# A token stage in three passes, with a seven-product up projection, in a one-core decoder step

## The chip, the core and the metric

The kernel runs on one NeuronCore of a Trainium2 chip. The metric is the device time of one execution in microseconds (us), from the first to the last instruction of the program on that core. The engines run side by side and wait for each other through semaphores: TensorE (PE; its weight loads are shown apart as PEld), VectorE (DVE), ScalarE (ACT), GpSimd (POOL) and SyncE (SP), whose queue issues transfers.

## What is computed

One layer of a hybrid decoder for a prompt of 2048 tokens and 8 x 4 sample tokens, 2080 in all, in 32-bit floats. After stick-breaking attention and a chunked MLP (both ahead of the part that the change touches) each token goes through

```python
hp = hp + mix_merge(o_sb, o_mlp, gn_sb, gn_mlp, w_out)       # two RMS norms, 1024 x 1024
y, conv_p = conv_ffn(rmsnorm(hp, norm_ffn_g), prefix, w_up, conv_w, conv_b, w_down)
hp = hp + y
hp = per_layer_embedding(hp, p, norm_ple_g, w_ple_gate, w_ple_proj)
# conv_ffn:
gate, up = split(hn @ w_up, 2)                # 1024 x 5632, D_FF = 2816
conv = conv_b + sum(conv_w[j] * gp[:, j:j + t] for j in range(3))   # causal, over tokens
y = (gelu(conv) * up) @ w_down                # 2816 x 1024
```

and a final RMS norm. Outputs are the normalised tokens, keys and values, and the last two gate rows of each sequence.

## The kernel before

The program has three phases: `project_mlp`, `attend` and `finish_tokens`. The change is in `finish_tokens`, with a few buffers that `attend` fills early (`join`).

`finish_tokens` takes the tokens in NB = 5 blocks of TB = 416, features on the 128 partitions and tokens along the row. A block goes through four parts before the next one begins: the output projection (8 slabs of weights, `out_products`), the up projection with convolution, gelu and gating (44 slabs, `up_pair`: two gate columns of 128 and two up columns), the down projection (24 slabs) and the per-layer embedding (12 slabs). All weights are read anew for each block. A slab is 1024 x 128 weights (512 KB), loaded by SP into one of four `raw` buffers.

Each product is exact to more than one rounded 32-bit pass: ScalarE casts a slab to the rounded form `w_hi` (`high`, L1802), VectorE makes the remainder `w_lo` (`low`, L1972), and the tokens are split in the same way into `x_hi` and `x_lo` or `f_hi` and `f_lo`. `split_product` (L58 to L60) then runs three matmuls of 128 x 128 weights on 416 columns: hi x hi, hi x lo, lo x hi. A slab is 8 x 3 = 24 matmuls into one of four PSUM banks `acc`.

In the up part VectorE scales the gate's sum by the inverse norm (`rs`), runs three convolution taps (L2092, L2095) over `gate` with two carried columns, ScalarE runs gelu (L1906), VectorE scales the up sum, multiplies, and splits the result. The gated rows of a block (22 x 128 features) stay in on-chip memory for its down projection. In the embedding part VectorE and ScalarE also prepare the next block's mix (`mix_scale`, `mix_high`, `mix_low`).

The order of work on every engine is the order in which its function issues it; engines are kept together by counting semaphores (`lo_split`, `slab_done`, `acc_free` and others). SP waits for a free `raw` buffer ahead of each slab. GpSimd has next to nothing to do in this phase.

## Time and profile before

| | us |
|---|---|
| median of 3 runs | 3101.62 (3099.98 to 3101.78) |
| span of the profiled execution, first to last instruction | 3100.2 |
| TensorE busy in it | 3043.5 |
| VectorE busy | 2028.5 |
| ScalarE busy | 1638.4 |
| GpSimd busy | 147.4 |

The profiled execution is one run; its own time is its span, and the page gives no other. TensorE's mean granted clock is 0.997 of full speed. Busy time of matmuls counts overlapping instructions once, and their ends are modelled, so starts are what to compare. The token stage runs from 1145 us to the end; one block takes 387 us.

### The profile page before, as it was taken

What the parts mean: (1) busy time and instruction counts of PE and PEld (TensorE: products, weight loads), DVE (VectorE), ACT (ScalarE), POOL (GpSimd) and SP (SyncE); (2) the same over time, 40 slices, a digit from 0 to 9 for tenths busy, and PEclk for the clock granted to TensorE, in tenths of its full rate; (3) what the DMA queues carried; (4) which work ended last, traced back from release to release, by engine and by line L of the source; (5) the groups of instructions that cost most, each with busy time, mean ns of one, the idle gap of its engine ahead of it and who ended that gap; (6) DMA issues with size and microseconds to landing.
All of it is one profiled execution on the core that took longest, in us unless ns stands there. A gap on an engine that the chain in (4) does not pass through costs nothing.

```text
span 3100.2 us, 51907 instructions
## 1 busy us (share of the span) xinstructions
PE 3043.5 (98%) x18572; PEld 2806.6 (91%) x18572; DVE 2028.5 (65%) x2725; ACT 1638.4 (53%) x2359; POOL 147.4 (5%) x277
## 2 busy tenths in 40 slices
PE   8999999899999999999999999999999999999998
PEld 6888888677778779999999999999999999999998
DVE  4222443779977987764777647776477764778745
ACT  5444311899999975543445434454354543545433
POOL 0000000222222200000000000000000000000000
PEclk9999999999999999999999999999999999999999
DMA  5324456766666655433544335443354433534332
GB/s 184 98 95 138 116 154 165 200 165 178 189 164 168 178 142 153 119 112 111 159 141 120 112 111 160 140 121 111 111 160 140 121 111 111 161 117 118 114 111 76
DMA packets 609905, 422.85 MB, mean 136 GB/s; under 512 B 40857, under 2 KB 566082, under 8 KB 609698
## 3 DMA queue, kind: packets, MB, share of 16 engines
q1 hardware_dynamic: 568676, 318.24, 36.1%
q0 software_dynamic: 20544, 67.19, 7.5%
q10 hardware_dynamic: 20512, 35.17, 3.2%
q8 instruction: 102, 1.67, 0.2%
q14 instruction: 71, 0.58, 0.1%
HBM read 367.26 MB, written 53.25 MB: 136 GB/s over the span
## 4 chain that ended last, share of the span: by engine, by line
PE 63%; DVE 0%; issue 0%; DVEq 0%; ACT 0%; ACTq 0%
PE pf_acc L60 21%; PE pf_acc L58 21%; PE pf_acc L59 20%; PE pf_ps_t L1710 1%; PE pf_ps_sum L1649 0%; PE pf_ps_sum L1658 0%; PE pf_ps_sum L1663 0%; PE pf_ps_t L1720 0%; PE pf_ps_t L1781 0%; DVE late_c L2056 0%; DVE late_ssum L1988 0%; DVEq L1586 0%; DVE late_u L1978 0%; DVE pf_h L2182 0%; ACT late_sq L1809 0%
## 5 line engine op out<-in xcount | busy, mean ns | idle before, releaser
L1802 ACT ACTIVATE late_w_hi<-ahead_raw 128x1024 fp32r<-128x1024 f32 x439 | 463.7, 1057 | 540.4 <-PE pf_acc L60 539.2
L60 PE MATMUL pf_acc<-pf_x_hi,late_w_lo 128*128 128x416 f32 x2080 | 734.1, 353 | 0.0
L58 PE MATMUL pf_acc<-pf_x_hi,late_w_hi 128*128 128x416 f32 x2080 | 733.1, 352 | 0.0
L59 PE MATMUL pf_acc<-pf_x_lo,late_w_hi 128*128 128x416 f32 x2080 | 726.0, 349 | 0.0
L1972 DVE TENSOR_TENSOR late_w_lo<-ahead_raw,late_w_hi 128x1024 fp32r<-128x1024 f32 x439 | 536.0, 1221 | 271.1 <-ACT late_w_hi L1802 270.3
L58 PE MATMUL pf_acc<-late_f_hi,late_w_hi 128*128 128x416 f32 x1280 | 453.3, 354 | 4.0 <-DVEq L2195 4.0
L60 PE MATMUL pf_acc<-late_f_hi,late_w_lo 128*128 128x416 f32 x1280 | 452.2, 353 | 0.0
L59 PE MATMUL pf_acc<-late_f_lo,late_w_hi 128*128 128x416 f32 x1280 | 447.6, 350 | 0.0
L59 PEld LDWEIGHTS pf_acc<-pf_x_lo,late_w_hi 128*128 128x128 f32 x2080 | 390.8, 188 | 8.0 <-issue 1.6
L58 PEld LDWEIGHTS pf_acc<-pf_x_hi,late_w_hi 128*128 128x128 f32 x2080 | 390.4, 188 | 3.7 <-issue 1.6
L60 PEld LDWEIGHTS pf_acc<-pf_x_hi,late_w_lo 128*128 128x128 f32 x2080 | 390.0, 187 | 2.3
L58 PE MATMUL proj_acc<-proj_w_hi,proj_x_hi 128*128 128x512 f32 x680 | 272.2, 400 | 6.8 <-DVE proj_w_lo L635 6.8
L1417 DVE TENSOR_TENSOR_SCAN at_rest<-at_rest 128x1151 f32<-128x1151 f32 (+7 forms) x64 | 223.0, 3484 | 78.1 <-ACT at_rest L1328 78.1
L60 PE MATMUL proj_acc<-proj_w_hi,proj_x_lo 128*128 128x512 f32 x680 | 266.2, 391 | 0.0
L59 PE MATMUL proj_acc<-proj_w_lo,proj_x_hi 128*128 128x512 f32 x680 | 266.0, 391 | 0.0
L58 PEld LDWEIGHTS pf_acc<-late_f_hi,late_w_hi 128*128 128x128 f32 x1280 | 240.7, 188 | 7.0 <-DVEq L2194 4.7
L59 PEld LDWEIGHTS pf_acc<-late_f_lo,late_w_hi 128*128 128x128 f32 x1280 | 241.1, 188 | 4.5 <-issue 0.6
L60 PEld LDWEIGHTS pf_acc<-late_f_hi,late_w_lo 128*128 128x128 f32 x1280 | 240.6, 188 | 1.6
L1326 ACT ACTIVATE at_beta<-at_ps_z,keep_sb_bias 128x768 f32<-128x768 f32 (+1 forms) x192 | 169.5, 883 | 11.1 <-PE at_ps_z L1182 3.6
L1188 PEld LDWEIGHTS at_ps_t<-keep_ident,at_rest 128*128 128x128 f32 x1088 | 116.5, 140 | 59.1 <-issue 50.5
L1328 ACT ACTIVATE at_rest<-at_ps_z,at_minus_bias 128x767 f32<-128x767 f32 (+2 forms) x192 | 169.0, 880 | 0.0
L1188 PE MATMUL at_ps_t<-keep_ident,at_rest 128*128 128x128 f32 x1088 | 159.3, 281 | 5.9 <-ACT at_kT L1316 3.1
(238 smaller groups left out, 4056.7 us busy)
## 6 DMA issues: line engine op xcount, KB each, us to landing
ahead_raw<-in_w_up_dram SPq DMA_DIRECT2D x220, 512.0 KB, 3.9
ahead_raw<-in_w_down_dram SPq DMA_DIRECT2D x80, 512.0 KB, 4.1
high_pages<-in_cache_k_dram POOLq DMA_DIRECT2D x128, 256.0 KB, 4.1
ahead_raw<-in_w_out_dram SPq DMA_DIRECT2D x40, 512.0 KB, 5.3
ahead_raw<-in_w_ple_gate_dram SPq DMA_DIRECT2D x40, 512.0 KB, 4.0
high_pages<-in_cache_v_dram POOLq DMA_DIRECT2D x64, 256.0 KB, 3.7
at_kT<-in_cache_v_dram POOLq DMA_DIRECT2D x64, 256.0 KB, 5.0
ahead_raw<-in_w_down_dram SPq DMA_DIRECT2D x40, 384.0 KB, 3.5
```

The source lines that it names most:

```text
L58: nc.tensor.matmul(out, stat_hi, mov_hi, start=first, stop=False)
L59: nc.tensor.matmul(out, stat_hi, mov_lo, start=False, stop=False)
L60: return nc.tensor.matmul(out, stat_lo, mov_hi, start=False, stop=last)
L1188: last = nc.tensor.transpose(bank[:, n % 4 * P:n % 4 * P + P], rest[s % 4][:, n * P:(n + 1) * P], keep["ident"][:, :])
L1326: nc.scalar.activation(beta[t % 3][:, c0:c0 + w], ps_z[at % 2][:, 0:w], ACT.Sigmoid, bias=bias[:, h:h + 1])
L1328: nc.scalar.activation(rest[t % 4][:, c0:c0 + w - skip], ps_z[at % 2][:, skip:w], ACT.Sigmoid, scale=-1.0, bias=minus_bias[:, h:h + 1]).th ...
L1417: nc.vector.tensor_tensor_scan(r, r, r, 1.0, ALU.mult, ALU.min).then_inc(product_done, 1)
L1710: done = nc.tensor.transpose(ps_t[n % NBANK_T][0:w, k * P:(k + 1) * P], h[:, 4 * half + k, tt * P:tt * P + w], keep["ident"][:, :])
L1802: nc.scalar.activation(w_hi[k % 4][:, :], raw[k % 4][:, :], ACT.Copy).then_inc(hi_split, 1)
L1972: nc.vector.tensor_tensor(w_lo[k % 4][:, :], raw[k % 4][:, :], f32(w_hi[k % 4][:, :]), ALU.subtract).then_inc(lo_split, 1)
```

## The change

The token stage becomes three passes over all tokens, with the tokens between them kept in memory as `H` (residual), `XN` (normalised) and `F` (gated rows).

- *Output pass*, five blocks of 416: output projection, residual, square sums (now added by GpSimd), and the normalised tokens, of which ScalarE makes the gain and GpSimd the product with the inverse norm. The block's tokens and the next block's mix are loaded and `H` and `XN` stored by SP.
- *Up pass*, three sets of 696 tokens (they overlap by 4), 22 steps each. In step g the 1024 x 256 weights of a gate and an up column are taken as four quarters of 512 x 128, the tokens as four quarters of 512 x 348, and seven products (`P1` to `P7`, each 4 x 3 matmuls of 348 columns) make what eight would. The four sums of weight quarters come from VectorE (`weight_sums`; GpSimd makes them for the first two steps), the four sums of token quarters from GpSimd, once a set. Products are added up partly in PSUM (`added_product`), partly by ScalarE (`keep_s1` and others copy a bank) and VectorE (`merge_c11`, `merge_c12`, `merge_up`). ScalarE does the first convolution tap, VectorE two. Gated rows go to `F`.
- *Down pass*, five blocks of 416: loads `F` and `H`, splits the gated rows (`f_high`, `f_lower`; for the next block during this block's embedding part), down projection, embedding, final norm.

All loops of this phase are written out. The early mix work of `attend` writes to other buffers (`mh`, `ml`, `wo_hi`, `wo_lo`); nothing else changes there. The core of the diff:

```diff
-SLABS, UNITS = 88, 76
...
-                up_pair(q4, u0, True)
-                with pe.Fori(1, NJ // 2) as jj:
-                    up_pair(q4 + jj, u0 + 4 * jj)
...
+NS, TH, NG = 3, 348, 66
+TS, HALF_K, SAMPLE = 2 * TH, 4, 32
+STARTS = (0, 692, 1384)
...
+PRODUCTS = ("P1", "P5", "P2", "P4", "P6", "P3", "P7")
+OPERANDS = ("B11", "T1", "B21", "T4", "T2", "B22", "T3")
+CHUNKS = ((0, 6), (6, 12), (12, 18), (18, 22))
...
+sequence = []
+for g in range(NG):
+    sequence.append((g, "P1"))
+    if g > 1:
+        sequence.append((g - 1, "P7"))
+    sequence += [(g, p) for p in ("P5", "P2", "P4")]
+    if g == 1:
+        sequence.append((0, "P7"))
+    sequence += [(g, "P6"), (g, "P3")]
+sequence.append((NG - 1, "P7"))
...
+            def load_mix(b):
+                need(sp, mix_lo, 8 * (b - 1))
...
+                sp.dma_start(mix[b % 2][:, :, :], MIXT[:, :, block(b)]).then_inc(mix_loaded, 16)
...
+            def load_x(b):
+                need(sp, xn_stored, 16 * (b - 1))
+                sp.dma_start(x[b % 2][:, :, :], XT[:, :, block(b)]).then_inc(x_in[b % 2], 16)
...
+            def store_h(b):
+                sp.wait_ge(res_done, 8 * b + 8)
+                sp.dma_start(H[:, :, block(b)], x[b % 2][:, :, :]).then_inc(h_stored, 16)
...
+            def store_xn(b):
+                sp.wait_ge(xn_made, 8 * b + 8)
+                sp.dma_start(XN[:, :, block(b)], x[b % 2][:, :, :]).then_inc(xn_stored, 16)
...
+            def load_staged(s):
+                need(sp, op_low, 7 * s)
+                sp.wait_ge(xn_stored, 16 * (2, 4, 5)[s])
...
+            def load_pair(g):
...
+                    sp.wait_ge(multiplied, after[g - 2, "P4"])
...
+            def store_f(g):
+                sp.wait_ge(f_made, g + 1)
...
+                    if n < SLABS_OUT:
+                        load_slab(n)
+                    if mt == 0 and b:
+                        store_h(b - 1)
+                        if b + 1 < NB:
+                            load_mix(b + 1)
...
+                    if mt == 3 and b:
+                        store_xn(b - 1)
+                        if b + 1 < NB:
+                            load_x(b + 1)
...
+                    if mt == 5 and b == 2:
+                        load_staged(0)
...
+            def add_square(b, mt):
+                pool.wait_ge(sq_made, 8 * b + mt + 1)
...
+                nc.gpsimd.tensor_tensor(ssum_a[:, :], ssum_a[:, :], sq_a[mt % 2][:, :], ALU.add).then_inc(sq_added, 1)
...
+            def normalise(b):
+                pool.wait_ge(rs_made, b + 1)
+                for kt in range(8):
+                    pool.wait_ge(hg_made, 8 * b + kt + 1)
+                    nc.gpsimd.tensor_tensor(x[b % 2][:, kt, :], x[b % 2][:, kt, :], rs_a[:, :], ALU.mult).then_inc(xn_made, 1)
...
+                pool.wait_ge(staged_in, 64 * (s + 1))
+                nc.gpsimd.tensor_tensor(t("T1"), t("B12"), t("B11"), ALU.subtract).then_inc(t_made, 1)
...
+            def out_block(b):
+                for mt in range(8):
+                    take_out(b, mt)
+                    out_part(b, mt, range(8))
+                    if mt == 0:
+                        mean_square_out(b - 1)
+                    if mt == 3 and b + 1 < NB:
...
+                if p == "P1":
+                    pe.wait_ge(w_low, 4 * g + 1)
+                    need(pe, s3_kept, g - 1)
...
+                if p == "P7":
+                    pe.wait_ge(s2_kept, g + 1)
...
+                if p in ("P6", "P3", "P7"):
+                    for kt in range(HALF_K):
+                        last = added_product(bank[:, 0:TH], tile_of(hi, kt), tile_of(lo, kt), op_hi[n][:, kt, :], op_lo[n][:, kt, :])
...
+            for g, p in sequence:
+                multiply(g, p)
...
+            def gained(b, rows):
...
+                act.wait_ge(h_stored, 16 * (b + 1))
+                for kt in rows:
+                    nc.scalar.activation(x[b % 2][:, kt, :], x[b % 2][:, kt, :], ACT.Copy, scale=col(G_FFN + kt)).then_inc(hg_made, 1)
...
+            def mix_square(b):
+                act.wait_ge(mix_loaded, 16 * (b + 1))
...
+            def op_high(s, i):
...
+                nc.scalar.activation(op_hi[n][:, :, :], staged[n][:, :, :], ACT.Copy).then_inc(op_cast, 1)
...
+            def keep_part(g, p, out, bank, kept, merged):
...
+                nc.scalar.activation(out[:, :], bank[g % 2][:, 0:TH], ACT.Copy).then_inc(kept, 1)
...
+            def first_tap(g):
+                j, w = g % NJ, WP if sampled(g) else TS
...
+            for g in range(NG + 1):
+                if g:
+                    first_tap(g - 1)
+                if g == 1:
+                    op_high(0, 6)
+                if g and next_set(g - 1):
+                    op_high(g // NJ, 5)
+                if g < NG:
+                    keep_s1(g)
+                if g == 0:
+                    op_high(0, 4)
+                    root_out(NB - 1)
+                if g < NG and next_set(g):
+                    op_high(g // NJ + 1, 0)
+                if g + 1 < NG:
+                    cast_a12(g + 1)
...
+            def op_lower(s, i):
...
+                nc.vector.tensor_tensor(op_lo[n][:, :, :], staged[n][:, :, :], f32(op_hi[n][:, :, :]), ALU.subtract).then_inc(op_low, 1)
...
+            def weight_sums(g):
+                e = g % 2
+                a11, a12, a21, a22 = (quarter(pair[e], n) for n in range(4))
+                dve.wait_ge(pair_in[e], 32 * (g // 2 + 1))
+                dve.wait_ge(multiplied, after[g - 2, "P6"])
+                nc.vector.tensor_tensor(quarter(s12[e], 0), a21, a22, ALU.add).then_inc(s_made, 1)
+                dve.wait_ge(multiplied, after[g - 2, "P7"])
+                nc.vector.tensor_tensor(quarter(s43[e], 1), a11, a21, ALU.subtract).then_inc(s_made, 1)
+                dve.wait_ge(s_made, 4 * g + 1)
+                nc.vector.tensor_tensor(quarter(s12[e], 1), quarter(s12[e], 0), a11, ALU.subtract).then_inc(s_made, 1)
+                dve.wait_ge(s_made, 4 * g + 3)
+                nc.vector.tensor_tensor(quarter(s43[e], 0), a12, quarter(s12[e], 1), ALU.subtract).then_inc(s_made, 1)
...
+            def merge_c11(g):
+                dve.wait_ge(multiplied, after[g, "P2"])
+                dve.wait_ge(s1_kept, g + 1)
+                nc.vector.tensor_tensor(gate[:, 2:TH + 2], bank_b[g % 2][:, 0:TH], s1[:, :], ALU.add).then_inc(c11_made, 1)
...
+                nc.vector.tensor_tensor(up[e][:, 0:TH], bank_d[e][:, 0:TH], s3[:, :], ALU.add).then_inc(c21_made, 1)
+                nc.vector.tensor_tensor(up[e][:, TH:TS], s3[:, :], s5[:, :], ALU.add).then_inc(c22_made, 1)
...
+            def f_lower(b, pr):
+                k = chunk_of(pr)
...
+            for g in range(NG + 1):
+                if g:
+                    merge_c12(g - 1)
+                    taps(g - 1)
+                if g and next_set(g - 1):
+                    op_lower(g // NJ, 4)
+                    op_lower(g // NJ, 5)
+                if g < NG and next_set(g):
+                    op_lower(g // NJ + 1, 0)
+                if g == 1:
+                    op_lower(0, 6)
+                if g:
+                    merge_up(g - 1)
+                if g and next_set(g - 1):
+                    op_lower(g // NJ, 6)
+                if 0 < g < NG - 1:
+                    weight_sums(g + 1)
+                if g + 1 < NG:
+                    low_a12(g + 1)
+                    low_s12(g + 1)
+                if g < NG and next_set(g):
+                    op_lower(g // NJ + 1, 1)
+                if g:
+                    gated(g - 1)
+                if g < NG:
+                    merge_c11(g)
+                if g < NG and next_set(g):
+                    op_lower(g // NJ + 1, 2)
+                if g + 1 < NG:
+                    low_a22(g + 1)
+                    low_s43(g + 1)
+                if g < NG and next_set(g):
+                    op_lower(g // NJ + 1, 3)
+                if g == NG - 1:
...
```

## Rows read from the trace of the kernel before

**Rows 1.** The page, busy us (share of the span) x instructions.
```profile
PE 3043.5 (98%) x18572; PEld 2806.6 (91%) x18572; DVE 2028.5 (65%) x2725; ACT 1638.4 (53%) x2359; POOL 147.4 (5%) x277
```

**Rows 2.** Windows of one block: out, up, down, embedding, next out.
```profile
core 0: us, PE busy (x) PEld busy (x) DVE busy (x) ACT busy (x) POOL busy (x), PEclk, DMA share, GB/s
1145.00:1184.00 39.00, 38.99 (x212) 38.25 (x213) 29.77 (x40) 19.50 (x28) 0.00 (x0) 0.96 0.72 208
1184.00:1384.00 200.00, 200.00 (x1059) 197.85 (x1058) 146.45 (x243) 99.25 (x112) 0.00 (x0) 1.00 0.42 123
1384.00:1485.00 101.00, 101.00 (x535) 99.75 (x534) 46.94 (x52) 36.87 (x46) 0.00 (x0) 1.00 0.39 112
1485.00:1532.00 47.00, 47.00 (x254) 46.13 (x253) 39.28 (x55) 25.94 (x39) 0.00 (x0) 1.00 0.54 163
```

**Rows 3.** TensorE in order of time: start us, us, line, shape, [idle before].
```profile
199.64 0.39 PE L59 MATMUL proj_acc<-proj_w_lo,proj_x_hi 128*128 128x512 f32 x1
...
201.22 0.39 PE L60 MATMUL proj_acc<-proj_w_hi,proj_x_lo 128*128 128x512 f32 x1
...
553.72 0.28 PE L1158 MATMUL at_ps_z<-front_k_hi,front_q 128*128 128x256 f32 x1
553.84 0.28 PE L1159 MATMUL at_ps_z<-front_k_lo,front_q 128*128 128x256 f32 x1
...
1145.01 0.51 PE L58 MATMUL pf_acc<-late_f_hi,late_w_hi 128*128 128x416 f32 x1 [4.02 <-DVEq L2195]
...
1148.44 0.44 PE L59 MATMUL pf_acc<-late_f_lo,late_w_hi 128*128 128x416 f32 x1
```

**Rows 4.** Pieces of the chain of waits: start us, us, what.
```profile
1189.26 0.70 PE pf_ps_sum L1649 x2
...
1447.22 0.70 PE pf_ps_sum L1663 x2
```

**Rows 5.** VectorE in order of time.
```profile
1515.32 1.22 DVE L1972 TENSOR_TENSOR late_w_lo<-ahead_raw,late_w_hi 128x1024 fp32r<-128x1024 f32 x1
1516.46 0.58 DVE L1988 TENSOR_TENSOR late_ssum<-late_ssum,late_sq 128x416 f32<-128x416 f32 x1
1516.96 0.58 DVE L1978 TENSOR_TENSOR late_c<-pf_acc,late_rs 128x416 f32<-128x416 f32 x1
...
1624.45 1.45 DVE L2095 SCALAR_TENSOR_TENSOR late_c<-late_gate,keep_cols,late_c 128x416 f32<-128x416 f32 x2 [0.15 <-DVE late_c L2092]
```

**Rows 6.** Groups by shape: count, busy us, mean ns, idle before.
```profile
L1972 DVE TENSOR_TENSOR late_w_lo<-ahead_raw,late_w_hi 128x1024 fp32r<-128x1024 f32 x439 | 536.0, 1221 | 271.1 <-ACT late_w_hi L1802 270.3
...
L2095 DVE SCALAR_TENSOR_TENSOR late_c<-late_gate,keep_cols,late_c 128x416 f32<-128x416 f32 x176 | 114.6, 651 | 24.7 <-DVE late_c L2092 12.5 <-DVE late_c L2095 0.6
...
L1906 ACT ACTIVATE late_c<-late_c,keep_cols 128x416 f32<-128x416 f32 x110 | 70.9, 644 | 143.9 <-DVE late_c L2095 143.2
...
L2014 DVE RECIPROCAL late_rs<-late_rs 128x416 f32<-128x416 f32 x10 | 27.5, 2753 | 11.7 <-ACT late_rs L1813 11.7
...
L1476 DVE TENSOR_TENSOR at_beta_s<-at_beta_s 128x512 f32<-128x512 f32 x30 | 20.6, 688 | 1.3
```

**Rows 7.** A large load: KB each, us from issue to landing.
```profile
ahead_mix<-XT ACTq DMA_DIRECT2D x5, 1664.0 KB, 10.0
```

**Rows 8.** GpSimd's groups.
```profile
L302 POOL TENSOR_SCALAR_AFFINE_SELECT pa_ws<-pa_ws 128x1024 f32<-128x1024 f32 x1 | 5.9, 5945 | 11.7 <-DMA pa_bs_raw<-in_b_spatial_dram 11.7
...
L737 POOL TENSOR_SCALAR_AFFINE_SELECT join_oT<-join_oT 128x128 f32<-128x128 f32 x1 | 0.3, 294 | 0.1
```

**Rows 9.** VectorE's waits in the up part, 1184 to 1384: us, times, longest.
```profile
DVE late_gate L1981 <- PE pf_acc L60: 28.0, 20, 1.7
```

**Rows 10.** Weight loads ahead of 256-column matmuls, in order of time.
```profile
552.11 0.19 PEld L1159 LDWEIGHTS at_ps_z<-front_k_lo,front_q 128*128 128x128 f32 x1
552.23 0.19 PEld L1158 LDWEIGHTS at_ps_z<-front_k_hi,front_q 128*128 128x128 f32 x1
```

More of the change, by code:

```diff
@@ L1062, in slot_use @@
                 return ("sum", last_g, last_k) if last_part else ("key", last_g, last_k, last_bi)
-        squares, MIX_AT = [join[n][i] for i in range(2) for n in ("c", "u")], 2
+        squares = join["squares"]
         with nc.Block() as block:
@@ L1790, in _ @@
+                for g, p in sequence:
+                    multiply(g, p)
+                    if (g, p) == (0, "P5"):
+                        mean_square_out(NB - 1)
+                for b in range(NB):
+                    down(b)
+                    ple(b)
                 token_mean_square(NB - 1)
@@ new lines, in _ @@
+                for pr in range(4, 11):
+                    f_high(0, pr)
+                for b in range(NB):
+                    last = b == NB - 1
+                    for mt in range(8):
+                        n = SLABS * b + 3 * mt
+                        high(n + 4)
+                        if b and mt == 0:
+                            token_root(b - 1)
+                        high(n + 5)
+                        if b and mt == 0:
+                            for k in range(4):
+                                way_out(b - 1, k)
+                        residual(b, mt)
+                        if b and mt < 2:
+                            way_out(b - 1, 4 + 2 * mt)
+                            way_out(b - 1, 5 + 2 * mt)
+                        if last and mt >= 2:
+                            rows_copy(mt - 2)
+                    root(b)
@@ L1937, in other_acts @@
+                            square(b, 1, 2 * q + e, h_ready, 8 * b + 2 * q + e + 1)
+                        if not last and q < 3:
+                            f_high(b + 1, 3 * q + 2)
                         if q == 3:
[L1938 to L1945 removed]
@@ new lines, in inverse_out, with mix_add @@
+                def inverse_out(b):
+                    dve.wait_ge(root_made, b + 1)
+                    nc.vector.reciprocal(rs_a[:, :], rs_a[:, :]).then_inc(rs_made, 1)
+                def mix_add(b):
+                    for kt in range(1, 4):
+                        dve.wait_ge(mix_sq, 4 * (b - 1) + kt + 1)
+                        if kt > 1:
+                            dve.wait_ge(mix_added, 3 * (b - 1) + kt - 1)
+                        nc.vector.tensor_tensor(squares[0][:, 0:TB], squares[0][:, 0:TB], squares[kt][:, 0:TB], ALU.add).then_inc(mix_added, 1)
@@ new lines, in taps @@
+                def taps(g):
+                    j, base = g % NJ, conv_steps(g)
+                    dve.wait_ge(tap_made, g + 1)
+                    w, per = (WP, 2) if sampled(g) else (TS, 1)
+                    for tap in (1, 2):
+                        weight = col(CONV_W0 + NJ * tap + j)
+                        if tap == 2:
+                            dve.wait_ge(conv_step, base + 1)
+                        nc.vector.scalar_tensor_tensor(cv[:, 0:w], gate[:, tap:tap + w], weight, cv[:, 0:w], ALU.mult, ALU.add).then_inc(conv_step, 1)
+                        if sampled(g):
+                            own = cv[:, WP:TS].rearrange("p (b t) -> p b t", b=8)
+                            if tap == 2:
+                                dve.wait_ge(conv_step, base + 2)
+                            nc.vector.scalar_tensor_tensor(own, gate_s[:, :, tap:tap + 4], weight, own, ALU.mult, ALU.add).then_inc(conv_step, 1)
+                    if sampled(g):
+                        dve.wait_ge(c12_made, g + 1)
+                        copy(last_rows[:, j, 0:2], gate[:, WP:WP + 2])
+                        done = copy(last_rows[:, j, 2:18].rearrange("p (b w) -> p b w", w=2), gate_s[:, :, 4:6])
+                        if g == NG - 1:
+                            done.then_inc(rows_kept, 1)
@@ L2201, in _ @@
+                low_out(2)
+                mix_inverse(0)
                 mix_scale(0, 0)
-                low(0, 3)
+                low_out(3)
                 for kt in range(1, 4):
@@ L2252, in program @@
+        join["wo_lo"] = [place(nc, f"wo_lo{n}", 39808 + 1024 * n, [P, 1024], F32R) for n in range(4)]
+        join["rs_sb"] = place(nc, "rs_sb", 44736, [P, 416])
+        join["squares"] = [place(nc, f"square{n}", 46880 + BANK * n, [P, BANK]) for n in range(4)]
         with ExitStack() as early:
```

1371 lines of the change are left out of this document (862 added, 509 removed).

## Prediction

> **What bounds the kernel now.** I read the page's busy shares first: TensorE 98%, VectorE 65% [rows 1]. A share over the whole span hides stages, so next the windows of one 416-token block of the token stage, 1145 to 1572 us: in all four parts (output projection, up projection with its convolution, down projection, per-layer embedding) TensorE is busy throughout, while VectorE has 146 of 200 us in the up part and 39 of 47 in the embedding part [rows 2]. TensorE's instructions in order of time show its one real wait in this stage, 4.02 us ahead of the first matmul [rows 3]. So the price of a matmul decides. Between two pieces of the chain of waits, the sum after the first up slab (1189.26) and the sum after the fifth down column (1447.22), lie 43 slabs of 24 matmuls and 5 x 66, 1362 in all: (257.96 - 0.70)/1362 = 0.1889 us per matmul of 416 columns [rows 4]. The up part is 5 x 44 x 24 = 5280 of them, 997.4 us.
>
> **What the change removes.** Seven half-size products take the place of eight: 66 steps (3 token sets x 22 column pairs) of 7 products of 4 x 3 matmuls, 5544 matmuls of 348 columns. What does a 348-column matmul cost? The trace has none, so bounds from its neighbours: two of 256 columns start 0.12 us apart, and eight of 512 columns run from 199.64 to 201.22, 0.2257 apart [rows 3]. A line from 256 to 416 gives 0.12 + 0.0689 x 92/160 = 0.1596; a price in proportion to columns 0.158; the slope from 416 to 512 carried downwards 0.1628. I take 0.1596, the line between the two nearest rows: 884.8 us, 13.4 us a step, **112.6 us gained**; the bounds give 121 and 95. The other products of the stage keep their number and width.
>
> **Can VectorE feed it?** A step gives VectorE 15 instructions. Back to back, a 1024-column subtraction takes 1.14 us to the next start and a 416-column one 0.50 [rows 5], so a column costs 1.05 ns; the three-operand form (0.651 at 416) costs some 0.07 more [rows 6]. Hence 348 columns 0.43, 512 columns 0.60, 696 columns 0.79 (three-operand 0.86), 1392 columns 1.53. A step: the merges with a PSUM operand and the two halves of the up branch 4 x 0.43 = 1.72; two taps 1.72; the four weight sums 4 x 0.60 = 2.40; low parts 3 x 1.14 + 0.60 = 4.02; the gating product 0.79; two places where an instruction needs its predecessor, 0.15 each as between taps now [rows 5]: 10.95 us. One wait comes in the line: the second merge of the gate, then ScalarE's first tap (696 columns; 0.644 at 416 [rows 6], so about 0.9), then VectorE's taps. That leaves VectorE idle some 1.1 us: 12.05 us against 13.4. In the last set, with sample tokens apart, about 1.0 more, 13.05. If each instruction cost its full duration (688 ns for 512, 1221 for 1024 [rows 6]), 0.08 more each, it would be 13.3. I take start to start, as the rows show it for just such runs. Order agrees: VectorE can end a merge of the up branch only after P7 of the step before, the second product in TensorE's order, at 3.8 + 0.8 us; from there to its last low part is 8.7 us, 13.3, while the next P1 needs only the first low part, done at about 9. TensorE so has 4.3 us ahead of VectorE. ScalarE has four kept parts, four casts, a tap and a gelu, about 7.5 us of 13.4. So the gain stands in the steps, but VectorE's cover is 1.3 us a step.
>
> **What it adds.** (a) *Output stage in its own pass.* It now loads tokens and mix and stores residual and normalised tokens: four transfers of 1.70 MB a block beside eight slabs of 0.52, 11.0 MB in 192 x 0.1889 = 36.3 us, 303 GB/s. The nearest row, the present output part, shows 208 GB/s at a busy share of 0.72, so 289 GB/s when full [rows 2]. SP issues in order: in a block, slab, residual store and the next mix go out some 3 us in, so mix lands at 3 + 3.9/0.289 + 2 = 18.5 us (a lone 1.70 MB load takes 10.0 now [rows 7]). ScalarE is queued behind it: four squares, root of the block before; on VectorE a reciprocal, a residual, a low part, three adds: about 27 us. TensorE wants the mix sum after the fourth slab, at 18.2. So about 9 us in each of three blocks, and about 5 in the first, whose slabs stand behind two 1.70 MB loads: 32 us; bounds 8 (all transfers in time, the same order) and 70 (next paragraph). After its 4.02 us idle TensorE ran ten matmuls from 1145.01 to 1148.44, 0.343 apart instead of 0.189, granted clock 0.96 over that window, so at 1.2 instead of 2.4 GHz at first [rows 2, 3]: 1.5 us lost. Four such waits, 6 us.
>
> (b) *GpSimd* gets 15 additions or products of 416 columns a block. It has no such row now. Its one select of 128 columns took 0.294 us, in proportion 0.95; its select of 1024 columns 5.945, in proportion 2.4 [rows 8]; below, nothing less than VectorE's 0.50. I take 0.95, the row nearest in width, as 14 us of 36 hide behind TensorE. At 2.4 they are 36 us of 36, the normalised tokens come 12 us later and ScalarE's squares with them: some 10 us more in four blocks. The Trainium skill (GPSIMD Engine Reference, section 3.1, Elementwise) measures 4497 ns for 2048 columns with two inputs; by that 416 cost an estimated 0.91 us, and the sum would not move. The Trainium skill's same page (GPSIMD Engine Reference, section 1, Specifications) says that GpSimd shares its memory ports with VectorE when that has two inputs in SBUF; no row here has both at work so, and this speaks for the upper end.
>
> (c) *Into the steps.* Operands of set 0 need four remainders of 1392 columns and a reciprocal of 2.75 us (6.1 + 2.75 [rows 6]) behind the last residuals, and P7 of step 0 waits for the last block's normalised tokens to be stored. About 8 us; bounds 4 and 18.
>
> (d) *Two changes of set*: seven remainders, 10.7 us of VectorE, against 4.3 us ahead and 2 x 1.36 spare: 3.7 us each, 7; bounds 2 and 20.
>
> (e) *Into the down pass*: the last six pairs of gated rows come back from memory behind their own store: 6; bounds 2 and 12. The remainders of the next block's gated rows (11 of 0.94 us) replace mix work of 12 instructions (about 6.6 us) in the embedding part, where VectorE has 8 us free [rows 2]: nothing, hidden by TensorE's 45 us; without that cover 4 us in each of four blocks.
>
> The weight loads themselves (1 MB a step, 0.36 MB stored) are 105 GB/s against 123 now: nothing.
>
> **Sum.** 3100.2 - 112.6 + 32 + 6 + 8 + 7 + 6 = 3046.6. The profiled span is 1.4 us under the median 3101.62 of the runs; I add that: **3048**.
>
> **Rivals.**
> 1. *VectorE sets the step* (the other side). For it: 12.05 of 13.4 is thin, full durations give 13.3, and the last set has more. Against it: VectorE shows overlap of instructions now and waits for TensorE 28 us in an up part [rows 9]. It decides from 66 x T + 59 = 997.4, T = 14.2 us. With full durations and one more hand-over of 0.9 that is 14.2, and 15.2 in the last set: 44 x 14.2 + 22 x 15.2 = 959, 3100.2 + 959 + 59 - 997.4 + 1.4 = 3122.
> 2. *The output pass is bound by GpSimd and the transfers*: loss there 70 instead of 32, 3086. For it: 303 GB/s against 289. Against: block 4 has no mix, and slabs run three ahead.
> 3. *Its transfers are hidden anyway*: 8 instead of 38 in (a), 3018. Against: the mix sum stands in TensorE's order.
> 4. *Weight loads set the pace, so narrower matmuls gain nothing*: 5544 x 0.1889 = 1047, 3211. For it: weight loads are busy 197.85 of 200 us in the up part [rows 2], 188 ns each. The Trainium skill (Perfetto Trace Analysis, "Identifying the Most-Contended Engine") takes this share as the measure of TensorE's headroom, and by it there is none. Against: where 256 columns are streamed, two loads of 0.19 us start 0.12 apart [rows 10]; the 188 are not the distance between loads.
>
> **Numbers.** Forecast as summed 0.64 (own range 3018 to 3085); rival 1 0.13, rival 2 0.10, rival 3 0.09, rival 4 0.04. 0.2% of 3101.6 is 6 us, about what this measurement can tell from no change. Faster: forecast, rivals 2 and 3, 0.82; same 0.03 and slower 0.15, from rivals 1 and 4 and the edge of 2. Range 3003 (rival 3 with the gain of 121) to 3105 (rival 1 begun), leaving out some 0.15 in all, most of it above.
>
> **What would show it.** Matmuls of 348 columns about 0.16 apart, steps of 13.4 us with TensorE waiting nowhere but at set changes; if VectorE bounds, TensorE waits there for low parts in each step. In the output pass one wait of 5 to 10 us a block before the mix sum; DMA share near 0.9. Two gaps at set changes, one of some us before the first down column. GpSimd's additions near 1 us. I am wrong if steps are longer than 14 us, if the 348-column distance stays at 0.19, or if the output pass costs over 250 us instead of 215.

## The result and the profile after

The changed kernel takes 3119.22 us (median of 4 runs, 3115.10 to 3120.49) against 3101.36 for the kernel before on the same chip: a ratio of 1.0056, 95% interval 1.0041 to 1.0070. It is 0.56% slower, 71 us above the forecast of 3048 and outside the range. Its profiled execution has a span of 3118.6 us, 18.4 more than before.

The page has TensorE at 95% where it was 98 [rows 1], and GpSimd at twice its time:

```profile
PE 2962.7 (95%) x18836; PEld 2722.0 (87%) x18836; DVE 2099.5 (67%) x2498; ACT 1651.8 (53%) x2564; POOL 307.4 (10%) x372
```

The windows of the new passes answer to those of one block [rows 2]. Output pass, into the steps, set 0, change of set, set 1, change, set 2, into the down pass:

```profile
core 0: us, PE busy (x) PEld busy (x) DVE busy (x) ACT busy (x) POOL busy (x), PEclk, DMA share, GB/s
1144.00:1399.00 255.00, 204.66 (x998) 193.65 (x998) 156.68 (x158) 107.69 (x172) 101.00 (x70) 0.90 0.67 209
1399.00:1500.00 101.00, 71.94 (x403) 68.75 (x403) 76.64 (x70) 44.49 (x64) 43.94 (x23) 0.89 0.40 125
1500.00:1740.00 240.00, 239.80 (x1496) 239.52 (x1496) 204.60 (x270) 131.19 (x186) 0.00 (x0) 0.99 0.34 102
1740.00:1810.00 70.00, 62.61 (x379) 61.07 (x378) 65.18 (x75) 31.98 (x48) 15.36 (x4) 0.98 0.45 139
1810.00:2040.00 230.00, 229.80 (x1446) 229.51 (x1445) 196.15 (x261) 123.96 (x175) 0.00 (x0) 1.00 0.36 106
2040.00:2060.00 20.00, 16.32 (x90) 15.49 (x89) 17.65 (x25) 11.70 (x17) 0.00 (x0) 0.91 0.25 71
2060.00:2330.00 270.00, 270.00 (x1700) 270.00 (x1699) 234.57 (x429) 143.69 (x224) 0.00 (x0) 1.00 0.38 114
2330.00:2360.00 30.00, 19.67 (x92) 18.62 (x91) 19.28 (x27) 13.90 (x19) 0.00 (x0) 0.79 0.58 191
```

Inside a set TensorE hardly waits, 0.4 us in the three long windows: 1700 matmuls in 270 us are 0.159 each. The time goes at the seams: 50 of 255 us idle in the output pass and 29 of 101 behind it, at granted clocks of 0.90 and 0.89.

TensorE's waits in the output pass (total us, times, longest), of which the prediction had neither the second nor the third:

```profile
PE pf_ps_sum L1963 <- DVE late_square L2512: 36.0, 4, 15.1
PE pf_acc L58 <- DVE late_ml L2528: 7.3, 1, 7.3
PE pf_ps_sum L1958 <- POOL late_ssum_a L1870: 5.5, 4, 1.5
PE pf_acc L58 <- DVEq L2681: 3.7, 1, 3.7
```

The last, 3.7 us, stands in the kernel before too, as 4.02 us [rows 3].

**Where the time is.** Three stretches add up.

- Output pass: its first product starts at 1144.61 and its last ends at 1399.06 (the first of the steps starts at 1406.26 after 7.20 idle), 254.4 us. 960 matmuls at 0.1889 and eight sums over features at 0.70 [rows 4], which stood in other parts before, are 181.3 and 5.6, so 67.5 are lost.
- Up pass: it ends at 2336.71, where the first down product follows without a wait: 937.7 us against 997.4 before. 66 steps of 13.35 (below) are 881.1 and the ninth sum 0.7, so 55.9 are lost.
- The rest, to 3118.6, is 781.9. Before it was 3100.2 - 1145.0 - 181.3 - 997.4 = 776.5, without the nine sums 770.2, so 11.7 are lost. TensorE waits 10.3 us there for gated rows, inside the first down column:

```profile
2336.71 0.36 PE L58 MATMUL pf_acc<-late_f_hi,late_w_hi 128*128 128x416 f32 x1
...
2347.42 0.69 PE L58 MATMUL pf_acc<-late_f_hi,late_w_hi 128*128 128x416 f32 x1 [6.00 <-DVE late_f_lo L2637]
...
2355.83 0.71 PE L58 MATMUL pf_acc<-late_f_hi,late_w_hi 128*128 128x416 f32 x1 [4.33 <-DVE late_f_lo L2637]
```

Against before: (254.4 - 181.3) + (937.7 - 997.4) + (781.9 - 776.5) = 18.8. The first product starts 0.4 us earlier than before, so the spans differ by 18.4.

### The profile page after: what moved, and what is told of

Its sections match the earlier page's. It is cut to its first block, busy times and chain, and to the rows that moved or that the text cites. A ratio compares the mean times of both kernels' runs of the same rounds, so it can differ in the third digit from the quotient of the medians.

```text
span 3118.6 us, 49252 instructions
## 1 busy us (share of the span) xinstructions
PE 2962.7 (95%) x18836; PEld 2722.0 (87%) x18836; DVE 2099.5 (67%) x2498; ACT 1651.8 (53%) x2564; POOL 307.4 (10%) x372
## 4 chain that ended last, share of the span: by engine, by line
PE 50%; DVE 7%; DMA 2%; issue 2%; ACT 1%; POOL 1%; SPq 0%; DVEq 0%; ACTq 0%; POOLq 0%
PE pf_acc L58 10%; PE pf_acc L60 10%; PE pf_acc L59 10%; PE pf_ps_t L58 2%; PE pf_ps_t L60 2%; PE pf_ps_t L59 2%; PE pf_acc L1991 2%; PE pf_acc L1992 2%; PE pf_acc L1993 2%; PE pf_ps_t L1991 2%; PE pf_ps_t L1992 2%; PE pf_ps_t L1993 2%; DMA late_mix<-MIXT 1%; DVE late_wo_lo L2495 1%; DVE late_mix L2517 1%
## 5 line engine op out<-in xcount | busy, mean ns | idle before, releaser
L2291 ACT ACTIVATE late_w_hi<-late_raw_d 128x1024 fp32r<-128x1024 f32 x180 | 173.3, 963 | 355.8 <-PE pf_acc L60 326.2
L58 PE MATMUL pf_acc<-late_f_hi,late_w_hi 128*128 128x416 f32 x960 | 340.3, 354 | 10.3 <-DVE late_f_lo L2637 10.3
L2631 DVE TENSOR_TENSOR late_w_lo<-late_raw_d,late_w_hi 128x1024 fp32r<-128x1024 f32 x180 | 198.9, 1105 | 220.6 <-ACT late_w_hi L2291 220.0
L60 PE MATMUL pf_acc<-late_f_hi,late_w_lo 128*128 128x416 f32 x960 | 340.2, 354 | 0.0
L2597 DVE SCALAR_TENSOR_TENSOR late_cv<-late_gate,keep_cols,late_cv 128x696 f32<-128x696 f32 (+1 forms) x132 | 132.6, 1004 | 71.6 <-ACT late_cv L2273 44.1
L2557 DVE TENSOR_TENSOR late_lo_s<-late_s,late_hi_s 128x1024 fp32r<-128x1024 f32 x132 | 169.8, 1286 | 0.0
L1316 ACT ACTIVATE at_aT<-at_ps_t 128x512 f32<-128x512 f32 (+1 forms) x320 | 159.6, 551 | 7.1 <-PE at_ps_t L1188 6.8
L1424 DVE TENSOR_TENSOR at_rest<-at_rest,at_beta 128x2176 f32<-128x2176 f32 x64 | 155.2, 2424 | 2.0
L58 PEld LDWEIGHTS proj_acc<-proj_w_hi,proj_x_hi 128*128 128x128 f32 x680 | 128.4, 189 | 32.1 <-issue 7.1
L60 PEld LDWEIGHTS proj_acc<-proj_w_hi,proj_x_lo 128*128 128x128 f32 x680 | 128.3, 189 | 27.8
```

The source lines that it names most:

```text
L58: nc.tensor.matmul(out, stat_hi, mov_hi, start=first, stop=False)
L60: return nc.tensor.matmul(out, stat_lo, mov_hi, start=False, stop=last)
L1316: nc.scalar.activation(out, src, ACT.Copy).then_inc(emptied_by(key), 1)
L1424: nc.vector.tensor_tensor(rest[s % 4][:, :], rest[s % 4][:, :], beta[s % 3][:, :], ALU.mult).then_inc(a_done, 1)
L2291: nc.scalar.activation(w_hi[n % 4][:, 0:w], raw[n % 4][:, 0:w], ACT.Copy).then_inc(high_made, 1)
L2557: nc.vector.tensor_tensor(out, of, f32(hi), ALU.subtract).then_inc(w_low, 1)
```

## Experiments

Each was timed in turn with the kernel before on one chip; the ratio is to that. Differences of some 6 us and less between two of the kernels (e2, e3, e7, e10, e11, e13, e14) lie within overlapping intervals: there the waits in the traces carry the reading, and the time only has to agree.

| run | on top of | us | ratio (95%) |
|---|---|---|---|
| e1 mix loaded a block earlier | changed | 3100.6 | 1.0000 (0.9991 to 1.0009) |
| e2 token sums of set 0 on VectorE | changed | 3114.1 | 1.0042 (1.0028 to 1.0056) |
| e3 first weight sums elsewhere | changed | 3114.1 | 1.0043 (1.0029 to 1.0056) |
| e4 last store in halves | changed | 3109.8 | 1.0032 (1.0020 to 1.0043) |
| e5 all four | changed | 3083.9 | 0.9946 (0.9932 to 0.9960) |
| e6 loads spread, adds earlier | e5 | 3070.3 | 0.9897 (0.9882 to 0.9912) |
| e7 sums, last normalising on VectorE | e6 | 3065.4 | 0.9885 (0.9870 to 0.9900) |
| e10 one more normalising on VectorE | e7 | 3063.8 | 0.9883 (0.9867 to 0.9898) |
| e11 mix sum a column earlier | e10 | 3058.3 | 0.9861 (0.9846 to 0.9876) |
| e13 last block's order | e11 | 3055.2 | 0.9852 (0.9836 to 0.9869) |
| e14 token sums back on GpSimd | e11 | 3060.6 | 0.9868 (0.9852 to 0.9885) |
| e8 four more additions a step | changed | 3254.7 | 1.0494 (1.0480 to 1.0509) |
| e12 two more additions a step | changed | 3157.3 | 1.0183 (1.0169 to 1.0197) |
| e9 short taps and gating | changed | 3106.1 | 1.0015 (1.0006 to 1.0024) |

### The seams, one edit each

The chain of waits of the changed kernel, from a late load to half-speed products in block 1:

```profile
1198.72 13.14 DMA late_mix<-MIXT
...
1212.34 1.41 ACT late_square L2178 x3
...
1214.28 2.75 DVE late_rs_a L2505
...
1220.58 1.28 DVE late_square L2512
...
1221.91 1.76 PE pf_ps_sum L1963 x2
1223.66 0.35 PE pf_acc L58
...
1227.48 0.35 PE pf_acc L60
...
1228.67 0.19 PE pf_acc L59
```

It is the chain of part (a): load, ScalarE's squares, VectorE's reciprocal ahead of its adds, TensorE. Behind it twelve products stand 0.35 apart, at 1.2 instead of 2.4 GHz, before the distance is 0.19 again.

**e1.**

```diff
-                            if b + 1 < NB:
-                                load_mix(b + 1)
...
+                        if mt == 4 and b + 2 < NB:
+                            sp.wait_ge(mix_sq, 4 * (b + 1))
+                            load_mix(b + 2)
```

> The mix of block b + 2 is loaded after the slab of column 4 of block b, instead of that of block b + 1 behind the residual store of block b; nothing else changes. Theory A (a serial chain from a late load: store, mix load, squares, mix sum): the waits for the mix sum in blocks 1, 2 and 3 (9.02, 8.08 and 15.05 us) fall below 1 us each, the half-speed clock behind them goes too; some 32 us of waits and 10 of clock, 45 us less than the changed kernel's 3119 (30 to 60 less). Theory D (the pass is bound by the bytes it moves): the same waits come back at slabs, residuals or the mix itself, less than 10 us gained, DMA share near 0.9.

18.6 us less. TensorE's waits in its output pass:

```profile
PE pf_ps_sum L1964 <- DVE late_square L2513: 17.3, 4, 8.5
PE pf_acc L58 <- DVE late_ml L2529: 8.2, 1, 8.2
```

Blocks 1 and 2 wait 2.46 us where they waited 9.02 and 8.08. Block 3 still waits 8.5: there the mix is in time, but ScalarE waits 8.93 us (at 1298.43) for a slab that is queued behind the mix and the four loads of staged tokens, and the DMA engines are busy all the while (share 1.00 from 1270 to 1296, 330 GB/s). So A holds in blocks 1 and 2, with 2.46 us left where it said under 1, and was over-sized: 18.6 us instead of 30 to 60. D, a pass bound by its bytes, is seen in this one stretch; for the whole pass the later versions rule it out.

**e2.** The four subtractions move from `operands(0)` on GpSimd in block 3 to VectorE in block 4:

```diff
-                        if b == 3 and mt == 5:
-                            operands(0)
...
+                        if not more and mt < 4:
+                            operand(("T1", "T2", "T3", "T4")[mt])
```

> The four token sums of set 0 (1392 columns each) are made by VectorE in block 4, where it has no mix work, instead of by GpSimd in block 3. Theory B (GpSimd's two-input work slows VectorE beside it): the four scalings of the mix in block 3, 12.32 us now, go back to about 2.4, the wait of 7.33 us for a low part in block 3 goes, with its half-speed clock: 11 us less than 3119 (6 to 16 less). Rival (VectorE is late in block 3 only because the mix is): the scalings stay above 8 us and the time within 4 us.

5.1 us less, where 6 to 16 were expected. In the changed kernel VectorE's four scalings stand beside GpSimd's subtractions; VectorE, then GpSimd, in order of time:

```profile
1342.20 12.32 DVE L2517 SCALAR_TENSOR_TENSOR late_mix<-late_mix,keep_cols,late_rs_sb 128x416 f32<-128x416 f32 x4
```
```profile
1340.41 3.21 POOL L1884 TENSOR_TENSOR late_staged_T<-late_staged_T,late_staged_B 128x1392 f32<-128x1392 f32 x1
1343.70 3.41 POOL L1886 TENSOR_TENSOR late_staged_T<-late_staged_B,late_staged_T 128x1392 f32<-128x1392 f32 x1
```

And in e2, with GpSimd idle:

```profile
1343.01 2.34 DVE L2515 SCALAR_TENSOR_TENSOR late_mix<-late_mix,keep_cols,late_rs_sb 128x416 f32<-128x416 f32 x4
```

12.32 against 2.34 us for the same four instructions, equally late in both: the rival falls, and the 7.33 us wait is gone. The output pass is 9.7 us shorter; only half of that came through, since the wait ahead of P1 of step 0 rose from 7.20 to 11.23.

**e3 and e4.** The chain into the steps in the changed kernel:

```profile
1384.89 3.18 POOL late_x L1876 x3
1388.09 7.13 DMA XN<-late_x
...
1395.36 2.45 POOL late_s L1899
...
1420.14 2.75 DVE late_rs_a L2505
1422.96 14.26 POOL late_x L1876 x8
1437.24 7.13 DMA XN<-late_x
1444.46 1.62 DVE late_lo_T L2539
1446.13 0.66 PE pf_acc L1991
```

Twice GpSimd's normalising and a store of 7.13 us stand ahead of work that needs only the memory: `s12_0` lies over block 3's tokens (`x1`), `lo_T3` over block 4's (`x0`).

```diff
+        s12_first, s43_first = at("s12_first", 46656, [P, 1024]), at("s43_first", 47680, [P, 1024])
...
-                        pool.wait_ge(xn_stored, 16 * (NB - 1))
+                        pool.wait_ge(mix_sum, NB - 1)
```

> The changed kernel, with the weight sums of step 0 first made where the squares of the mix lay, free by then, not over the tokens of block 3, whose store they wait for. Theory A (a shared piece of memory): GpSimd starts these sums before the store ends at 1395 us, the waits of 7.20, 1.73 and 1.53 us ahead of the first products fall to some 2 in all, about 9 us less than 3119 (5 to 13 less). Rival (GpSimd and ScalarE are late with what else stands ahead of the sums): the wait ahead of P1 of step 0 stays above 6 us, under 3 us gained; in the kernel with all four edits together it was 7.72.

```diff
+                    if b == NB - 1:
+                        for half, done in ((0, xn_half), (1, xn_stored)):
+                            sp.wait_ge(xn_made, 8 * b + 4 * half + 4)
...
-                        dve.wait_ge(xn_stored, 16 * NB)
+                        dve.wait_ge(xn_half, 16)
```

> The last block's normalised tokens are stored in two halves, and the low part of T3, which lies over the first half, waits for that half alone. Theory A (a shared piece of memory ties the first step's P7 to the store): the wait of 11.70 us ahead of P7 of step 0 falls to about 3, 8 us less than 3119 (4 to 11 less). Rival (GpSimd's eight products, 14.26 us, set it, whatever the store does): the wait stays above 8 us, under 4 us gained.

e3 (run after e5): 5.2 us less, the wait ahead of P1 3.73 us instead of 7.20; the two behind it, 1.74 and 1.54, stay, so A's "some 2 in all" was not reached. e4: 9.4 us less, the wait ahead of P7 4.31 instead of 11.70. In both traces the output pass, which neither edit touches, is 2 us shorter too (252.4 and 252.5), so the shared places cost nearer the 3.5 and 7.4 us by which the waits fell: at P7 what A said, at P1 less than half of it.

**e5.**

> The three edits of the kernels beside it, and a fourth: the weight sums of step 0 are first made where the squares of the mix lay, free by then, not over the tokens of block 3, whose store they wait for. If the losses at the seams (theories A and B) are what ate the gain: 45 + 11 + 8 and about 10 for the fourth, 3119 - 74 = 3045, with 3030 to 3070, under the kernel before (3101). If the output pass is bound by its bytes or by VectorE: above 3095.

3083.9, 35 us less than the changed kernel and faster than the kernel before, but 39 short of what was expected and outside the range. The four alone gave 38, so nothing was added by going together; the expectations had been too high, most for the mix.

### What was left at the seams

**e6.** `load_staged(0)` goes out one load a column in block 3; `mix_add` moves from column 2 to 1, the mean square of the block before half a column later.

```diff
-                        if mt == 5 and b == 2:
-                            load_staged(0)
+                        if b == 3 and mt in (1, 2, 5, 6):
+                            load_staged(0, (1, 2, 5, 6).index(mt))
```

> On top of the four edits together (3084 us): the four loads of set 0's staged tokens (0.71 MB each) go out one by one in block 3 instead of all at once in block 2 behind the mix; the adds of the mix squares stand one column earlier on VectorE; the mean square of the block before is taken half a slab later on TensorE. Theory A (late chains and a crowded queue of transfers): the wait of 8.83 us for the mix sum in block 3 falls under 1, three of 2.46 and four of 0.8 to 1.5 go, and the half-speed clock behind them: about 27 us less, 3057 (3045 to 3068). If the output pass is bound by its bytes: the waits move to other loads, above 3078.

13.6 us less than e5, where 27 were expected. The wait of 8.83 and two of 2.46 are gone and the first, 3.86, is 0.77; two new ones stand at the start of each of blocks 2, 3 and 4, for the low parts of the mix. In block 2 of e6:

```profile
1227.96 0.43 PE L58 MATMUL pf_acc<-late_mh,late_wo_hi 128*128 128x416 f32 x1 [2.53 <-DVE late_ml L2552]
...
1232.56 0.72 PE L58 MATMUL pf_acc<-late_mh,late_wo_hi 128*128 128x416 f32 x1 [1.35 <-DVE late_ml L2555]
```

A wait taken out here let the next link of the same chain show.

**e7 and e10.** First the weight sums of steps 0 and 1 and block 4's normalising go from GpSimd to VectorE, then block 3's normalising.

```diff
-                        if b == NB - 1 and mt == 4:
-                            sums12(0)
-                            sums43(0)
...
-                normalise(NB - 1)
...
+                        if not more and mt == 5:
+                            sums12(0)
+                            sums43(0)
...
+                normalise_last()
```

> On top of the kernel with loads spread: the weight sums of steps 0 and 1 (8 of 512 columns) and the normalising of the last block (8 of 416) on VectorE instead of GpSimd. Theory B (GpSimd's two-input work stretches VectorE's low parts to 2.0 us from 1.2): the waits ahead of P1 and P7 of step 0 (7.72 and 4.31 us in the kernel with four edits) fall to about 3 and 1, some 8 us less than the kernel with loads spread (3 to 14 less). Rival (VectorE, with 9 us more to do in the last block, is late for P1 in its turn): as slow or slower than that kernel.

> On top of the kernel with sums and the last normalising on VectorE (3065 us): block 3's normalising too, so that GpSimd only adds squares in the last block. Theory B: GpSimd's 12.01 us there hold up its own additions, ScalarE waits 8.16 us for one of them, and the casts for the first step stand behind it; without it the wait of 8.50 us ahead of P1 of step 0 falls to 2, the half-speed clock with it: 9 us less, 3056 (3050 to 3062). Rival (VectorE's own work in the last block sets the start of the steps): no gain.

e7: 4.9 us less than e6; the wait ahead of P7 is gone, that ahead of P1 went from 7.73 to 8.50. e10: 5.84 there, where 2 was expected, and a time within 2 us of e7, inside the uncertainty: GpSimd's normalising was not the main thing that held P1.

**e11.** From block 1 on squares, adds, mix sum, root and scaling stand a column earlier:

```diff
-                        if mt == 3 and b + 1 < NB:
+                        if mt == 2 and b + 1 < NB:
                             mix_mean_square(b + 1)
```

> On top of that: from block 1 on, squares, adds, mix sum, root and scaling of the next mix one column earlier. Theory A: the waits of 2.5 to 4 us for the low parts of the mix at the start of blocks 2, 3 and 4 go, and the half-speed clock behind them, about 13 us less than the kernel beside it (8 to 18 less). Rival (VectorE is full in the output pass, 36 of 51 us busy in a row, so the same work is only late elsewhere): within 4 us.

5.5 us less, where 8 to 18 were expected: low parts still wait, 1.71 and 1.51 us in blocks 3 and 4. Its output pass:

```profile
1144.00:1349.00 205.00, 192.47 (x998) 184.64 (x998) 162.02 (x173) 110.09 (x175) 76.11 (x58) 0.99 0.83 255
```

The same 998 matmuls take 50 us less than in the changed kernel, at 255 GB/s instead of 209: the bytes had not bound it (D).

**e13 and e14.** Only the order in the last block, and GpSimd's token sums once more where the rest is in time:

```diff
-                        if not more and mt == 6:
+                        if not more and mt == 5:
                             low_a12(0)
                             low_s12(0)
```

> On top of the kernel with the mix sum earlier (3058 us): in the last block the token sums, the first step's weight sums, its casts and its low parts stand one to three columns earlier in the orders of VectorE and ScalarE; the work is the same. If the wait of 7.58 us ahead of P1 of step 0 comes from the written order (the cast of the first weights stands behind the square of column 6, which stands behind VectorE's sums): it falls under 2, the half-speed clock with it, 8 us less, 3050 (3045 to 3055). If VectorE's work in the last block itself fills the time: it stays above 5, within 4 us of 3058.

> The kernel with the mix sum earlier, but the four token sums of set 0 made by GpSimd in the last block again. Theory B (GpSimd's two-input work and VectorE's hold each other up): the four take 3.2 to 3.6 us each, as in the changed kernel, against 1.6 on VectorE; VectorE's two-input work beside them is stretched by half or more, and the first step starts later: 5 to 15 us more than 3058. Rival (GpSimd takes load off VectorE, and their sharing costs nothing that TensorE waits for): 3058 or less.

e13: the wait ahead of P1 is 3.74 us instead of 7.58, the time 3.1 us less, with intervals that overlap. About half of the wait was the written order; what holds the other half was not tried apart. e14: 2.3 us more, again within the intervals, less than the 5 to 15 expected; the price is seen in the trace, where VectorE's eight normalising products beside the sums take

```profile
1336.24 8.88 DVE L2566 TENSOR_TENSOR late_x<-late_x,late_rs_a 128x416 f32<-128x416 f32 x8
```

instead of 4.09 in e11, and the wait ahead of P1 is 10.49 instead of 7.58. B holds for the engines; what it costs TensorE at this place is small.

B shows at one more place in every run, and none tried it. Three steps into sets 0 and 1 GpSimd makes the token sums of the next set, and VectorE's work beside them is held up. In the changed kernel, VectorE shortly before and beside the sums, one of GpSimd's sums, and TensorE behind them:

```profile
1473.17 1.92 DVE L2597 SCALAR_TENSOR_TENSOR late_cv<-late_gate,keep_cols,late_cv 128x696 f32<-128x696 f32 x2 [1.00 <-ACT late_cv L2273]
...
1479.73 1.22 DVE L2557 TENSOR_TENSOR late_lo_s<-late_s,late_hi_s 128x1024 fp32r<-128x1024 f32 x1
...
1485.35 4.22 DVE L2557 TENSOR_TENSOR late_lo_s<-late_s,late_hi_s 128x1024 fp32r<-128x1024 f32 x1
...
1490.99 6.16 DVE L2597 SCALAR_TENSOR_TENSOR late_cv<-late_gate,keep_cols,late_cv 128x696 f32<-128x696 f32 x2 [1.00 <-ACT late_cv L2273]
```
```profile
1484.96 3.53 POOL L1886 TENSOR_TENSOR late_staged_T<-late_staged_B,late_staged_T 128x1392 f32<-128x1392 f32 x1
```
```profile
1498.70 0.63 PE L1991 MATMUL pf_acc<-late_hi_B,late_hi_s 128*128 128x348 f32 x1 [3.83 <-ACT late_s L2252]
```

Two taps take 6.16 us instead of 1.92, a remainder 4.22 instead of 1.22. From one gelu to the next that step takes 22.05 us in set 0 and 21.95 in set 1; set 2, with no next set to prepare, has no such step. TensorE waits 3.83 and 3.43 us there, and 3.9 still in e11. What moving these sums would give back was not run.

### Does VectorE set the step?

**e8, e12 and e9.** More VectorE work in each step (e8 as shown, e12 with the first two parts), or less (e9):

```diff
+                    for n, part in enumerate((a11, a12, a21, a11)):
+                        need(dve, again, 4 * (g - 2) + n)
+                        nc.vector.tensor_tensor(spare[:, :], part, a22, ALU.add).then_inc(again, 1)
```
```diff
-                        nc.vector.scalar_tensor_tensor(cv[:, 0:w], gate[:, tap:tap + w], weight, cv[:, 0:w], ALU.mult, ALU.add)
+                        nc.vector.scalar_tensor_tensor(cv[:, 0:16], gate[:, tap:tap + 16], weight, cv[:, 0:16], ALU.mult, ALU.add)
...
-                    mult(up[e][:, :], up[e][:, :], cv[:, :]).then_inc(f_made, 1)
+                    mult(up[e][:, 0:16], up[e][:, 0:16], cv[:, 0:16]).then_inc(f_made, 1)
```

> The changed kernel with four more additions of 512 columns on VectorE in each of steps 2 to 65, some 2.7 us a step, their result unused. If TensorE sets the step and VectorE's idle 2.0 us of 13.6 can all be used: 64 x 0.7 = 45 us more than 3119 (20 to 80 more). If only the predicted 1.3 us can be used: 90 more. Rival (VectorE sets the step already): all of it, 64 x 2.7 = 175 more.

> The changed kernel with two more additions of 512 columns on VectorE in each of steps 2 to 65 (four cost 135.6 us, so 0.64 of their 2.76 us a step were hidden): 64 x (1.38 - 0.64) = 47 us more than 3119 (35 to 60 more), VectorE stood 0.64 us from setting the step. Were the cover the predicted 1.3: 5 more. Were none of it cover and four additions only cheaper than their duration (2.12 us, 0.53 each): 68 more.

> The changed kernel with the two later taps of the convolution and the gating product done on 16 of 696 columns (this part of the gated rows is left out), some 2.2 us less on VectorE in each step. If TensorE sets the step: 3119 within 10 us, the waits at the changes of set and into the down pass a little shorter. Rival (VectorE sets the step): 66 x 2.2 = 145 us less, or less than that by what TensorE then sets.

e8 costs 135.5 us, between the cases expected, e12 38.1, and e9 gains 13, 3 more than was expected. The totals mislead; the distance of ScalarE's gelus, one a step, does not. In the changed kernel, two right behind a change of set and two later:

```profile
1771.63 0.86 ACT L2280 ACTIVATE late_cv<-late_cv,keep_cols 128x696 f32<-128x696 f32 x1
1783.80 0.86 ACT L2280 ACTIVATE late_cv<-late_cv,keep_cols 128x696 f32<-128x696 f32 x1
...
1855.88 0.86 ACT L2280 ACTIVATE late_cv<-late_cv,keep_cols 128x696 f32<-128x696 f32 x1
1869.23 0.86 ACT L2280 ACTIVATE late_cv<-late_cv,keep_cols 128x696 f32<-128x696 f32 x1
```

In e8, then in e12:

```profile
1643.01 0.86 ACT L2283 ACTIVATE late_cv<-late_cv,keep_cols 128x696 f32<-128x696 f32 x1
1657.95 0.86 ACT L2283 ACTIVATE late_cv<-late_cv,keep_cols 128x696 f32<-128x696 f32 x1
```
```profile
1651.83 0.86 ACT L2283 ACTIVATE late_cv<-late_cv,keep_cols 128x696 f32<-128x696 f32 x1
1665.30 0.86 ACT L2283 ACTIVATE late_cv<-late_cv,keep_cols 128x696 f32<-128x696 f32 x1
```

13.35 us is TensorE's step (84 x 0.159). Where VectorE is behind it runs at its own pace: 12.17. Four additions make that 14.94, two 13.47, 0.69 and 0.65 for each; e9 makes it 11.26, and its steps inside the sets stay 13.35. So VectorE stands 1.2 us from setting the step (0.6 in the last set, where it is 12.77). The reading behind e12's expectation, a cover of 0.64, was wrong: it had divided e8's total by 64 steps. That 38.1 lies in its range is luck: the additions stand in 64 steps, 43 in sets 0 and 1 and 21 in the last, and by them e8 loses 43 x 1.59 + 21 x 2.18 = 114 us and e12 43 x 0.12 + 21 x 0.73 = 20; the other 21 and 18 stand at the seams, by subtraction.

## Why the prediction was wrong

**The steps were right.** Products of 348 columns stand 0.159 apart (0.1596 predicted), a step is 13.35 us (13.4), VectorE's own 12.17 (12.05) and 12.77 in the last set (13.05). 116 us were gained where 112.6 were forecast. Rival 1 is out by e9, whose steps stay as long with less work on VectorE, and by TensorE's full windows. Rival 4 too: weight loads are busy 239.52 of 240 us and narrower products gain all the same.

**Part (c), "Into the steps", is the step that failed**: 8 us, 18 at most, against some 40 (55.9 lost in the up pass, less 9.7 and 5.7 at the changes of set, where 379 and 90 matmuls of 0.159 stand in 70 and 20 us). 29 of them are waits of TensorE. The prediction counted remainders and a reciprocal. It named the wait of P7 for the last store, but put no chain behind that: 2.75 + 14.26 + 7.13 + 1.62 us from the root to the low part, 11.70 of waiting. The same pattern at P1, over block 3's tokens, it did not see, nor GpSimd's token sums beside the third step, 3.83 of waiting. e3 and e4 shorten the two waits by 3.5 and 7.4 us; e7 and e13, whose edits stand mostly there, gave 5 and 3. The other waits into the steps were not taken out one by one.

**Part (a)** was within its bounds, mis-sized: 67.5 us against 32 + 6; the pass took 254.4 us, over the 250 that the prediction had named as a sign of being wrong. The mechanism was as told, the load behind a residual store (9.02 and 8.08 for the predicted 9). Block 3 has 15.05, where the staged tokens are loaded beside the mix; 7.33 follow from GpSimd beside VectorE, and 5.5 from GpSimd's last addition of squares. The waits sum to 49.7. Of the other 18, for which 6 stood in the sum, 9.3 are 61 products that stand some 0.35 apart; the rest was not taken apart. Rival 2 had nearly this size, but not the cause: in e6 GpSimd still makes every addition of squares and every normalising, and the pass takes 212.7 us; in e11 the bytes fit into 205. The 289 GB/s that the prediction took for full DMA engines was low: 330 in e1.

**Part (b)**, 0.95 us and hidden: where the trace of before had none [rows 8], GpSimd's groups in the changed kernel are

```profile
L1876 POOL TENSOR_TENSOR late_x<-late_x,late_rs_a 128x416 f32<-128x416 f32 x40 | 54.0, 1383 | 47.6 <-ACT late_x L2172 41.9 <-DVE late_rs_a L2505 5.7
L1870 POOL TENSOR_TENSOR late_ssum_a<-late_ssum_a,late_sq_a 128x416 f32<-128x416 f32 x35 | 48.4, 1384 | 109.8 <-ACT late_sq_a L2161 108.6
```

1.38 us, not 0.95. With VectorE idle one takes 1.09 (e10, at 1348.99), and the eight products of the last normalising, beside VectorE, take 14.26, 1.78 each. The Trainium skill (GPSIMD Engine Reference, section 1, Specifications) says that GpSimd shares its memory ports with VectorE when that reads two inputs from SBUF; the trace agrees, with 12.32 against 2.34 us on VectorE's side. The prediction cited the rule and left it out of the sum; what it cost TensorE stands in the other parts, as the waits of 7.33, 3.83 and 3.43 us.

**Part (d)** 15 against 7, inside its bounds: 5.7 at the change to set 2, and 9.7 at that to set 1, where GpSimd's token sums are beside it. **(e)** 12 against 6, at its upper bound. Sum by the measured terms: 3100.2 - 116.3 + 67.5 + 40.5 + 15.4 + 11.7 = 3119. Beyond the forecast (c) holds some 32 us of this and (a) 29; with the excess of one of them taken out the sum is near 3090, inside the range, so it took both.

The seams were what stood between the change and its gain: with them mended one by one the same change runs at 3055.2, 1.5% faster than the kernel before and 7 us from the forecast. Still open there (e11): 2.6 us of waits at a change of set, 3.9 beside GpSimd's token sums, and 5.4 and 4.4 in the first down column, for which nothing was tried.

## What to carry to other kernels

When a stage is split off into its own pass, price its two ends as chains of their own: from the last product through every engine, store and reload, and through each buffer that lies over another's memory, to the first product of the next pass. Take the pace of a second engine from the stretches where it is behind, not from its busy share or from a total divided by the steps. An engine given "free" work can hold up the one that it was to relieve: here GpSimd's subtractions made four of VectorE's instructions five times as long, and its own normalising put 14.26 us ahead of the first step's P7.

## What the runs showed of the hardware

GpSimd and VectorE stretch each other: four three-operand instructions of 416 columns took 12.32 us on VectorE beside GpSimd's subtractions and 2.34 without, while GpSimd's own sums of 512 columns took 2.44 us with VectorE at work and 1.28 with it idle (changed kernel, 1395.36 and 1397.88). In the up pass two taps of 696 columns took 6.16 us beside such subtractions and 1.92 before them. After 9.02 us of waiting twelve products ran 0.35 us apart instead of 0.19; in the whole output pass 61 products stand so, which is 9.3 of the 18 us that it lost beyond its 50 us of waits.
